# A two-layer trunk on one core: lead of the weight residue, place of a branch, order of the last expert

## The chip, the cores and the metric

One core of a Trainium2 chip runs the whole program. The metric is device time in microseconds (us) of one execution. PE is TensorE (matrix products), DVE is VectorE, ACT is ScalarE, POOL is GpSimd, SP is SyncE, whose queue starts the weight loads. PE's granted clock is printed as 1.00 (2.4 GHz) or 0.50 (1.2 GHz).

## The reference, cut to what matters

T = 264 tokens (a prompt of 256 and 8 samples), D = 1024, two layers, float32 in and out.

```
n = rmsnorm(h); z = n @ w_in          # 7 sections of 1024 columns
A = (causal conv of width 4 over x_lru -> recurrent unit, times gelu(y_lru)) @ w_a_out
B = (causal conv of width 3 over C * x_sc, times B) @ w_b_out
h += (sigmoid(m_a) * A + sigmoid(m_b) * B) @ w_o
h += swiglu(rmsnorm(h))               # layer 0
h += top-2-of-8 experts(rmsnorm(h))   # layer 1
h += sigmoid(rmsnorm(h) @ w_ple_gate) * (p @ w_ple_proj)
```

After both layers a final rmsnorm gives the output.

## The kernel before, in words

**Units.** A weight matrix passes in units of 1 MB (1024 rows by 256 columns): SP loads a unit into one of four slots of `raw`; ACT writes `wh`, its half-precision part (`hi(n)`, L986); DVE writes the rest, `wl` (`lo(n)`, L1431); PE makes 48 products of it (L546 to L548), and ACT takes the two sums out of PSUM (`evac`, L1030). PE starts unit n when `hi(n)` and `lo(n)` are done and the sums of unit n-2 have been taken out, since `acc` has two halves.

**Front of a mixer and of the FFN.** The first four units of the matrix (n0 to n0+3) run as `early_matrix` on `hx`, h times the gain before the norm's factor is known. `early_stats` (L616) sums the squares, ACT makes `std` and `var` (`stats`), and DVE makes the norm (L1530 to L1551). In a mixer DVE then goes four times through this loop:

```
for u in range(SEC):
    evacuated(n + u)
    xa[u] *= rstd                      # L1657, signals xa_scaled
    lo(n + u + 1 + LEAD)               # LEAD is 3
    vec_e.wait_ge(tap_ready, ...)
    conv(ua, xa, 4, row, bias, u)      # L1567, six instructions
```

ACT's own order beside it is `hi`, `evac`, `first_tap` for u = 1, 2, 3: `hi(n0+u+3)`, `evac(n0+u)`, `first_tap(u-1)`, and for the next section `hi(n0+7)`, a square, `evac(n0+4)`, `first_tap(3)`, then `hi(n0+8)`. `first_tap(u)` (L1138) waits for `xa_scaled` of u. In mixer 0 four copies to `pt` stand before `hi(n0+7)`, and a table load with a small exponential before `hi(n0+8)`. All orders are written out by hand; each engine works through its own.

**Experts.** Twelve 1 MB units `gate_up` for each expert come through a ring of six slots, six 1 MB pieces of the down product (`down`, L914, in float32) through one of five. `gather` (L844) collects at most 96 tokens (CAP) for an expert, `scatter` (L861, L862) puts them back. Tokens beyond 96 go through a branch, `with pe.If(spilled > 0)`, that PE, ACT and DVE reach between the routing and the first gather; with these inputs it is not taken.

**End.** After the last expert come ple(1) (gate matrix and embedding), the final norm, 24 transposes (L962) and the output.

Of the kernel before, what the change touches and what calls it, by code (L numbers as in the profile page):

```python
# [12 lines left out]
P = 128  # L13
# [78 lines left out]
def program(nc, a, o):  # L92

    ctx = ExitStack()
    with ctx:
# [68 lines left out]
        d_slot += [x[:].rearrange("p c t -> p (c t)")[:, 0:UNIT] for x in (xa, ub)]  # L164
        sq = sa
# [9 lines left out]
        yrows = w1_flat[:, 0:3 * D].rearrange("p (t n) -> p t n", t=3)  # L175
# [57 lines left out]
        h_out, h_ready, g16_ready = sem("h_out"), sem("h_ready"), sem("g16_ready")  # L233
# [17 lines left out]
        sp_ye, sp_sc, sp_h, sp_pass = sem("sp_ye"), sem("sp_sc"), sem("sp_h"), sem("sp_pass")  # L251
        y_out, old_out = sem("y_out"), sem("old_out")
# [9 lines left out]
        AX_VEC = 2  # L262
# [19 lines left out]
        AX_OUT = AX_NORM[-1]  # L282

# [4 lines left out]
        def _(sp):  # L288
# [24 lines left out]

            def mixer(l):
# [9 lines left out]
                matrix(a["w_a_out"][l], N_MIX[l] + 28)  # L324
                matrix(a["w_b_out"][l], N_MIX[l] + 32)
                matrix(a["w_o"][l], N_MIX[l] + 36)
# [16 lines left out]
            dn = a["moe_w_dn"][0].rearrange("e (c p) m -> p e c m", p=P)  # L343
# [17 lines left out]
            def load_dn(i):  # L361

                e, g = i // DN_U, i % DN_U
                if i < 2:
                    sp.wait_ge(xm_ready, 8)
                elif i == 2:
                    sp.wait_ge(aux_full, AX_ROUTED)
                elif i < D_SLOTS:
                    sp.wait_ge(fill_full[0], 1)
                else:  # L370
                    sp.wait_ge(dn_mm, i - D_SLOTS + 1)
                sp.dma_start(d_slot[i % D_SLOTS].rearrange("p (c m) -> p c m", c=2),
                             dn[:, e, 2 * g:2 * g + 2, :]).then_inc(d_loaded[i % D_SLOTS], 16)

# [10 lines left out]
            for i in range(2, D_SLOTS):  # L385
                load_dn(i)
# [22 lines left out]
        def _(pool):  # L409
# [30 lines left out]
            for l in range(LAYERS):  # L440
                pool.dma_start(prows[:, l, 0, :], a["p_prompt"][l, 0, 0:P, :]).then_inc(p_loaded, 16)
                pool.dma_start(prows[:, l, 1, :], a["p_prompt"][l, 0, P:2 * P, :]).then_inc(p_loaded, 16)
                pool.dma_start(prows[0:NSAMP, l, 2, :], a["p_sample"][l, :, 0, :]).then_inc(p_loaded, 16)
# [51 lines left out]
        def _(pe):  # L495
# [10 lines left out]
            def unit(n, slot, half, x, k_chunks, cols, x0=0, at=None, it=None, step=0,  # L506
# [35 lines left out]
                for m in range(cols // P):  # L542
                    bank = acc[:, 2 * half + m, 0:T]
                    for k in range(k_chunks):
# [6 lines left out]
                    if between and m == 0:  # L551
                        between()
                last.then_inc(unit_mm, 1)

            def early_unit(n, turn, between=None):
# [7 lines left out]
                for k in range(C):  # L563
# [11 lines left out]
                    if between and k == C - 3:  # L575
                        between()
                last.then_inc(unit_mm, 1)

            def early_matrix(n, turn, stats):

                early_unit(n, turn, early_stats if stats == 0 else None)
                for u in range(1, SEC):
                    unit(n + u, u, u % 2, hx, C, 256, between=early_stats if stats == u else None)
# [26 lines left out]
            def early_stats():  # L610
# [5 lines left out]
                nc.tensor.matmul(bank[:, 0:T], ones[:], sq[:, 0, :], start=True, stop=True).then_inc(aux_full, 1)  # L616
# [20 lines left out]
            def columns(bank, src, c):  # L637

                nc.tensor.transpose(bank[:, 0:P], src[:, 0, c * P:(c + 1) * P], ident[:])
                nc.tensor.transpose(bank[:, P:2 * P], src[:, 1, c * P:(c + 1) * P], ident[:])  # L640
                return nc.tensor.transpose(bank[:, SEQ:T], src[0:NSAMP, 2, c * P:(c + 1) * P], ident[0:NSAMP, 0:NSAMP])

            def samples_in_full():

                for c in range(C):
# [6 lines left out]
                    if c == 3:  # L652
                        small_rows()

            def small_rows():
                pe.wait_ge(const_ready, N_CONST)
                pe.wait_ge(small_loaded, 16 * len(ROWS))
# [8 lines left out]
            def embeddings():  # L666
                pe.wait_ge(p_loaded, 16 * (3 * LAYERS + 1))
                for l in range(LAYERS):
                    for c in range(PC):
                        columns(aux_bank(), prows[:, l], c).then_inc(aux_full, 1)  # L670

            pe.wait_ge(const_ready, N_FIRST)
            keep_warm(8)
            pe.wait_ge(x_loaded, 48)
            samples_in_full()
            pe.wait_ge(h_out, C)

            def mixer(l):
                n0 = N_MIX[l]
                early_matrix(n0, 2 * l, 0 if l else 1)  # L680
# [37 lines left out]
            early_matrix(N_GU, 1, 0)  # L718
# [60 lines left out]
            pe.wait_ge(aux_done, AX_POS)  # L779
            spilled = pe.value_load(flag[0:1, 0:1], min_val=0, max_val=1)  # L780
            pe.wait_ge(aux_done, AX_ROUTED)
            with pe.If(spilled > 0):

                with pe.Fori(0, SPILLS) as p:
                    with pe.Fori(0, NE) as e:
                        q = p * NE + e
                        pe.wait_ge(sp_sel, q + 1)
                        pe.wait_ge(sp_h, q * C + 1)
                        for c in range(C):
                            bank = aux[:, c // 4, (c % 4) * CAP:(c % 4 + 1) * CAP]  # L790
                            for i in range(6):
                                t, n = i // 2, TOK[i // 2][1]
                                nc.tensor.matmul(bank, nt[0:n, i % 2, t, c * P:(c + 1) * P], sel[0][0:n, t, :],
                                                 start=(i == 0), stop=(i == 5))
                        for t, (_, n) in enumerate(TOK):
                            last = nc.tensor.matmul(aux[0:CAP, 2, 0:2], sel[0][0:n, t, :], prs_e[0:n, t, :],
                                                    start=(t == 0), stop=(t == 2))
                        slots_by_token(aux[:, 3, :], sel[0]).then_inc(sp_gat, 1)
                        with pe.Fori(0, EC) as j:
                            pe.wait_ge(sp_x, q + 1)  # L800
                            pe.wait_ge(sp_w, (q * (EC + C) + j) * 32 + 32)
                            pe.wait_ge(sp_gu, q * EC + (j + 1))
                            for g in range(2):
                                for k in range(C):
                                    w = ow[:, g * 1024 + k * P:g * 1024 + (k + 1) * P]
                                    last = nc.tensor.matmul(acc[:, g, 0:CAP], w, xg_f[:, k, :], start=(k == 0),
                                                            stop=(k == C - 1))
                            last.then_inc(sp_used, 1)
                        with pe.Fori(0, C) as j:
                            pe.wait_ge(sp_hid, (q + 1) * EC + 1)  # L810
                            pe.wait_ge(sp_w, (q * (EC + C) + j) * 32 + (EC + 1) * 32)
                            for k in range(EC):
                                last = nc.tensor.matmul(acc[0:CAP, 2, 0:P], hid_f[:, k, :], ow[:, k * P:(k + 1) * P],
                                                        start=(k == 0), stop=(k == EC - 1))
                            last.then_inc(sp_used, 1)
                            pe.wait_ge(sp_ye, q * C + (j + 1))
                            pe.wait_ge(sp_h, q * C + (j + 1))
                            nc.tensor.matmul(acc[:, 3, 0:T], y_f[0:CAP, :], sel_f[0:CAP, :], start=True,
                                             stop=True).then_inc(sp_sc, 1)
                pe.wait_ge(sp_h, SPILLS * NE * C + 1)  # L820
            with pe.Else():
                pe.nop()

# [80 lines left out]
            def down(i):  # L904
# [6 lines left out]
                w = d_slot[i % D_SLOTS].rearrange("p (c m) -> p c m", c=2)  # L911
# [8 lines left out]

            for g in range(4):
                gather(0, g)
            by_token(0)
            for e in range(-1, NE):
# [18 lines left out]

            k = FILL["t", NE - 1, 0]
            pe.wait_ge(fill_done[k % 2], k // 2 + 1)
            pe.wait_ge(hid_e_ready, NE * BLOCKS)
            for c in range(C):
                if c >= 4:
                    pe.wait_ge(sc_done, c - 3)
                scatter_into(acc[:, c % 4, :], NE - 1, c).then_inc(sc_full, 1)  # L950
# [5 lines left out]
            norm_stats()  # L956
# [10 lines left out]
        def _(act):  # L967
# [81 lines left out]
            for name in ROWS:  # L1049
# [10 lines left out]
                act.dma_start(vrows[r:r + n, :], src).then_inc(small_loaded, 16)  # L1060
# [3 lines left out]
            def small_rows():  # L1064

                r_mix, r_ffn = v("norm_mix"), v("norm_ffn")
# [1055 lines left out]
```

## Time and profile before

| what | value |
|---|---|
| median of three runs | 1192.95 us (1192.92 to 1193.67) |
| the profiled execution | 1193.82 us, span of the trace 1192.1 us |
| PE busy | 1153.6 us |
| DVE busy | 875.0 us |
| ACT busy | 645.4 us |
| mean granted clock of PE | 0.987 |

The span runs from the first to the last instruction of the core; the execution's time is 1.7 us more. Busy times of engines overlap, so their sum says nothing; what counts is which engine waits and for whom.

### The profile page before, as it was taken

What the parts mean: (1) busy time and instruction counts of PE and PEld (TensorE: products, weight loads), DVE (VectorE), ACT (ScalarE), POOL (GpSimd) and SP (SyncE); (2) the same over time, 40 slices, a digit from 0 to 9 for tenths busy, and PEclk for the clock granted to TensorE, in tenths of its full rate; (3) what the DMA queues carried; (4) which work ended last, traced back from release to release, by engine and by line L of the source; (5) the groups of instructions that cost most, each with busy time, mean ns of one, the idle gap of its engine ahead of it and who ended that gap; (6) DMA issues with size and microseconds to landing.
All of it is one profiled execution on the core that took longest, in us unless ns stands there. A gap on an engine that the chain in (4) does not pass through costs nothing.

```text
span 1192.1 us, 27219 instructions
## 1 busy us (share of the span) xinstructions
PE 1153.6 (97%) x11887; PEld 928.4 (78%) x11887; DVE 875.0 (73%) x977; ACT 645.4 (54%) x664; POOL 26.8 (2%) x60
## 2 busy tenths in 40 slices
PE   6999999999999999999999996999999999999998
PEld 4888888888888888788888884877767767777466
DVE  4986896878766668995987766977686676866465
ACT  5665744466454446666564445855556455554242
POOL 4000001000000001000001000000000000000000
PEclk8999999999999999999999998999999999999999
DMA  9565566555665654366576546999999999999501
GB/s 282 171 221 201 176 212 205 189 177 177 211 197 190 207 183 158 121 210 213 163 229 198 179 177 253 381 408 398 375 393 372 390 382 370 407 374 333 185 1 37
DMA packets 171067, 289.30 MB, mean 243 GB/s; under 512 B 5195, under 2 KB 132187, under 8 KB 170954
## 3 DMA queue, kind: packets, MB, share of 16 engines
q1 hardware_dynamic: 169040, 283.20, 67.2%
q0 software_dynamic: 1728, 4.16, 1.1%
q8 instruction: 77, 1.26, 0.4%
q10 hardware_dynamic: 202, 0.51, 0.2%
q14 instruction: 20, 0.16, 0.0%
HBM read 286.53 MB, written 1.52 MB: 242 GB/s over the span
## 4 chain that ended last, share of the span: by engine, by line
PE 85%; DVE 9%; ACT 3%; issue 1%; DMA 1%; ACTq 0%; DVEq 0%
PE acc L546 15%; PE acc L548 14%; PE acc L547 14%; PE aux L914 14%; PE acc L901 5%; PE acc L899 5%; PE acc L900 5%; DVE wl L1431 2%; PE acc L538 2%; PE acc L531 2%; PE acc L532 2%; PE aux L844 1%; PE aux L712 1%; PE aux L690 1%; DVE xb L1551 1%
## 5 line engine op out<-in xcount | busy, mean ns | idle before, releaser
L546 PE MATMUL acc<-xn,wh 128*128 128x264 f16 x1280 | 354.0, 277 | 2.4 <-ACT xa L1030 0.9
L547 PE MATMUL acc<-xn,wh 128*128 128x264 f16 x1280 | 354.1, 277 | 0.0
L548 PE MATMUL acc<-xn,wl 128*128 128x264 f16 x1280 | 354.1, 277 | 0.0
L1431 DVE SCALAR_TENSOR_TENSOR wl<-raw,wh 128x2048 f16<-128x2048 f32 x124 | 283.4, 2289 | 93.4 <-ACT wh L986 93.1
L986 ACT ACTIVATE wh<-raw 128x2048 f16<-128x2048 f32 x124 | 235.6, 1903 | 0.0
L901 PE MATMUL acc<-ga,wl 128*128 128x96 f16 x1536 | 199.5, 206 | 0.6 <-issue 0.6
L900 PE MATMUL acc<-ga,wh 128*128 128x96 f16 x1536 | 199.5, 206 | 0.3 <-issue 0.3
L899 PE MATMUL acc<-ga,wh 128*128 128x96 f16 x1536 | 199.5, 206 | 0.0
L1437 DVE SCALAR_TENSOR_TENSOR wl<-raw,wh 128x2048 f16<-128x2048 f32 x64 | 144.3, 2288 | 58.9 <-ACT wh L995 58.9
L995 ACT ACTIVATE wh<-raw 128x2048 f16<-128x2048 f32 x64 | 122.1, 1911 | 100.8 <-PE acc L901 97.0
L900 PEld LDWEIGHTS acc<-ga,wh 128*128 128x128 f16 x1536 | 150.3, 98 | 7.8 <-issue 7.6
L899 PEld LDWEIGHTS acc<-ga,wh 128*128 128x128 f16 x1536 | 150.3, 98 | 7.1 <-issue 6.8
L901 PEld LDWEIGHTS acc<-ga,wl 128*128 128x128 f16 x1536 | 150.2, 98 | 0.4 <-issue 0.4
L546 PEld LDWEIGHTS acc<-xn,wh 128*128 128x128 f16 x1280 | 125.5, 98 | 22.2 <-issue 2.2
L547 PEld LDWEIGHTS acc<-xn,wh 128*128 128x128 f16 x1280 | 125.5, 98 | 19.2
L548 PEld LDWEIGHTS acc<-xn,wl 128*128 128x128 f16 x1280 | 125.5, 98 | 19.0
L1030 ACT ACTIVATE ot<-acc 128x528 f32<-128x528 f32 x47 | 28.7, 610 | 118.3 <-PE acc L548 91.4
L546 PE MATMUL acc<-ga,wh 128*128 128x264 f16 x240 | 66.3, 276 | 0.7 <-ACT sg L1030 0.7
L547 PE MATMUL acc<-ga,wh 128*128 128x264 f16 x240 | 66.2, 276 | 0.0
L548 PE MATMUL acc<-ga,wl 128*128 128x264 f16 x240 | 66.2, 276 | 0.0
L1437 DVE SCALAR_TENSOR_TENSOR wl<-sa,wh 128x2048 f16<-128x2048 f32 x16 | 36.7, 2292 | 31.1 <-ACT wh L995 31.1
L995 ACT ACTIVATE wh<-sa 128x2048 f16<-128x2048 f32 x16 | 30.6, 1912 | 25.1 <-PE acc L901 25.0
(306 smaller groups left out, 1735.7 us busy)
## 6 DMA issues: line engine op xcount, KB each, us to landing
raw<-in_moe_w_gu SPq DMA_DIRECT2D x64, 1024.0 KB, 10.4
raw<-in_w_in SPq DMA_DIRECT2D x56, 1024.0 KB, 5.1
raw<-in_ffn_w_gu SPq DMA_DIRECT2D x24, 1024.0 KB, 5.2
sa<-in_moe_w_gu SPq DMA_DIRECT2D x16, 1024.0 KB, 9.5
xb<-in_moe_w_gu SPq DMA_DIRECT2D x16, 1024.0 KB, 11.0
raw<-in_ffn_w_dn SPq DMA_DIRECT2D x12, 1024.0 KB, 5.1
ya<-in_moe_w_dn SPq DMA_DIRECT2D x10, 1024.0 KB, 7.6
sg<-in_moe_w_dn SPq DMA_DIRECT2D x10, 1024.0 KB, 7.3
```

Of the source, the lines that this page charges most:

```text
L546: nc.tensor.matmul(bank, hi, x[:, 0, x0 + k, :], start=(k == 0), stop=False)
L547: nc.tensor.matmul(bank, hi, x[:, 1, x0 + k, :], start=False, stop=False)
L548: last = nc.tensor.matmul(bank, lo, x[:, 0, x0 + k, :], start=False, stop=(k == k_chunks - 1))
L899: nc.tensor.matmul(bank, hi, x[:, 0, k, :], start=first, stop=False)
L900: nc.tensor.matmul(bank, hi, x[:, 1, k, :], start=False, stop=False)
L901: last = nc.tensor.matmul(bank, lo, x[:, 0, k, :], start=False, stop=end)
L914: last = nc.tensor.matmul(aux[0:CAP, 2 + half, :], hid_e[:, 2 * g + k, :], w[:, k, half * 512:(half + 1) * 512], start=(2 * g + k == 0), s ...
L986: nc.scalar.activation(wh[:, s, 0:size], raw_slot[s][:, 0:size], ACT.Copy, scale=WS).then_inc(hi_done, 1)
L995: nc.scalar.activation(wh[:, j % SLOTS, :], g_slot[j % G_SLOTS], ACT.Copy, scale=WS).then_inc(g_hi, 1)
L1030: nc.scalar.activation(dst, psum_ready(n), func, scale=scale).then_inc(evac_done, 1)
L1431: op(V.scalar_tensor_tensor(out=wl[:, s, 0:size], in0=raw_slot[s][:, 0:size], scalar=WS, in1=wh[:, s, 0:size], op0=ALU.mult, op1=ALU.subtr ...
L1437: op(V.scalar_tensor_tensor(out=wl[:, j % SLOTS, :], in0=g_slot[j % G_SLOTS], scalar=WS, in1=wh[:, j % SLOTS, :], op0=ALU.mult, op1=ALU.su ...
```

## The change

1. **Start.** The two `norm_mix` rows come on a semaphore of their own and are turned on PE first (`first_gains`); the other small rows (`small_rows`) move on PE and ACT from ahead of the first unit into the second early unit. The samples' embeddings are turned as a full block.
2. **Sums and lead.** `early_stats` moves, in the FFN and mixer 1, from the first early unit to the second; all three fronts now do it inside the second early unit. In both mixers DVE writes `lo(n0+4)` ahead of the norm, and each later `lo` of the first two sections stands one unit further ahead in DVE's order. ACT's order of `hi` and `first_tap` stays.
3. **Branch.** The branch for overflowing tokens moves on PE, ACT and DVE to between the last norm's sums and the output; what it must then compute again is added inside it. POOL keeps its own. The 18 filler products behind the last norm's sums go.
4. **Loads.** Pieces 3 and 4 of the first expert's down weights leave the place behind the gather and are loaded during mixer 1, behind `w_a_out` and `w_b_out`. The last piece (47) goes into a slot of the gate ring.
5. **Last expert.** Its down product runs first for columns 0 to 511 over all six pieces, then for 512 to 1023, with the scatter of the first four chunks in between.

```diff
-                    if between and k == C - 3:
-                        between()
...
+                        if between and (m, k) == (0, C // 2 - 1):
+                            between()
...
-                early_matrix(n0, 2 * l, 0 if l else 1)
+                early_matrix(n0, 2 * l, early_stats if l else first_stats)
...
-                    if u == 1 - l:
+                    if u == 1:
+                        if l == 0:
+                            small_rows()
                         stats()
...
-                if l == 0:
-                    lo(2)
-                    lambdas()
-                lo(n0 + LEAD)
+                if l == 0:
+                    lo(2)
+                lo(n0 + LEAD)
+                lo(n0 + LEAD + 1)
+                if l == 0:
+                    lambdas()
                 norm(v("norm_mix", l))
...
-                    lo(n + u + 1 + LEAD)
+                    lo(n + u + 2 + LEAD)
                     vec_e.wait_ge(tap_ready, SEC * l + u + 1)
                     conv(ua, xa, 4, row, bias, u)
...
-                    if u < SEC - 1:
-                        lo(n + u + 1 + LEAD)
+                    if u < SEC - 2:
+                        lo(n + u + 2 + LEAD)
...
-            pe.wait_ge(aux_done, AX_POS)
+            pe.wait_ge(aux_done, AX_ROUTED)
...
-            spilled = pe.value_load(flag[0:1, 0:1], min_val=0, max_val=1)
-            pe.wait_ge(aux_done, AX_ROUTED)
-            with pe.If(spilled > 0):
...
+            spilled = pe.value_load(flag[0:1, 0:1], min_val=0, max_val=1)
+            norm_stats(0)
+            with pe.If(spilled > 0):
...
+            down_half(0, range(2, DN_U))
...
+            down_half(1, range(2))
+            scatter_last(range(4))
+            down_half(1, range(2, DN_U))
+            scatter_last(range(4, C))
```

In the order of the instructions, three places matter.

DVE at the start of mixer 0: `sa` holds the squares, `wl` is written by `lo`, L1530 and L1642 are the norm's first instruction. Before:

```order
L1483 TENSOR_TENSOR sa<-sa 128x264 [waits dv]
L1431 SCALAR_TENSOR_TENSOR wl<-raw,wh 128x2048 [waits hi_done]
L1608 TENSOR_SCALAR hb<-vec 128x32 [waits aux_done]
L1611 SCALAR_TENSOR_TENSOR lam_a<-vec 128x16
L1431 SCALAR_TENSOR_TENSOR wl<-raw,wh 128x2048 [waits hi_done]
L1530 RECIPROCAL rstd<-std 128x264 [waits aux_done]
```

With the change:

```order
L1595 TENSOR_TENSOR rtmp<-sa 128x264 [waits dv]
L1543 SCALAR_TENSOR_TENSOR wl<-raw,wh 128x2048 [waits hi_done] x3
L1721 TENSOR_SCALAR hb<-vec 128x32 [waits aux_done]
L1724 SCALAR_TENSOR_TENSOR lam_a<-vec 128x16
L1642 RECIPROCAL rstd<-std 128x264 [waits aux_done]
```

Between the last sum and the norm stood `lo(2)` and `lo(3)`; now `lo(4)` is a third.

ACT behind the sums of mixer 0: the first two `wh` are `hi(3)` and `hi(4)`, L1138 and L1231 are `first_tap(0)`, the `wh` behind it is `hi(5)`. Before:

```order
L986 ACTIVATE wh<-raw 128x2048 [waits w_loaded3]
L986 ACTIVATE wh<-raw 128x2048 [waits unit_mm,w_loaded0]
L1014 ACTIVATE root<-eps 128x1
L1016 ACTIVATE std<-aux,eps 128x264 [waits aux_full]
L1017 ACTIVATE var<-aux,eps 128x264
L1030 ACTIVATE xa<-acc 128x2x264 [waits unit_mm]
L1025 ACTIVATE xn<-xb 128x528 [waits nf_ready] x4
L1138 ACTIVATE w<-xa,vec 128x256 [waits xa_scaled]
L1138 ACTIVATE w<-xa,vec 128x256
L986 ACTIVATE wh<-raw 128x2048 [waits unit_mm,w_loaded1]
```

With the change:

```order
L1078 ACTIVATE wh<-raw 128x2048 [waits w_loaded3]
L1078 ACTIVATE wh<-raw 128x2048 [waits unit_mm,w_loaded0]
...
L1164 ACTIVATE vec<-aux 128x4x125
L1106 ACTIVATE root<-eps 128x1
L1108 ACTIVATE std<-aux,eps 128x264 [waits aux_full]
L1109 ACTIVATE var<-aux,eps 128x264
L1122 ACTIVATE xa<-acc 128x2x264 [waits unit_mm]
L1117 ACTIVATE xn<-xb 128x528 [waits nf_ready] x4
L1231 ACTIVATE w<-xa,vec 128x256 [waits xa_scaled,aux_done]
L1231 ACTIVATE w<-xa,vec 128x256
L1078 ACTIVATE wh<-raw 128x2048 [waits unit_mm,w_loaded1]
```

The small rows' four copies (the last is shown) stand between `hi(4)` and the statistics; `hi(5)` still stands behind `first_tap(0)`, which waits for `xa_scaled`. DVE's write of `wl` behind its first scaling of `xa` was `lo(4)` and is `lo(5)`.

PE between the routing and the first gather (L844, L833): L605 and L625 are filler products. Before:

```order
L747 MATMUL aux<-identh,xn 8x128 x7
L605 MATMUL acc<-identh 128x512 x6
L780 TENSOR_LOAD flag [waits aux_done]
L780 ISA x2
L782 COMPARE_AND_BRANCH [waits aux_done]
L784 UNCONDITIONAL_BRANCH
...
L782 UNCONDITIONAL_BRANCH [waits sp_h]
L821 UNCONDITIONAL_BRANCH
L844 MATMUL aux<-ga,w 128x96 [waits sel_ready]
L844 MATMUL aux<-ga,w 128x96 x23
```

With the change:

```order
L780 MATMUL aux<-identh,xn 8x128 [waits aux_done]
L780 MATMUL aux<-identh,xn 8x128 x7
L625 MATMUL acc<-identh 128x512 x6
L833 MATMUL aux<-ga,w 128x96 [waits sel_ready,aux_done]
L833 MATMUL aux<-ga,w 128x96 x23
L833 MATMUL aux<-ga,w 128x96 [waits fill_done0]
```

The load of the flag and the branch around the body are gone from here; the gather follows the filler products directly.

## Rows read from the trace of the kernel before

**Rows 1.** The page, part 1: busy time, share of the span, instructions.

```profile
PE 1153.6 (97%) x11887; PEld 928.4 (78%) x11887; DVE 875.0 (73%) x977; ACT 645.4 (54%) x664; POOL 26.8 (2%) x60
```

**Rows 2.** Waits of PE over the whole span: us in total, times, longest.

```profile
PE aux L844 <- issue: 6.4, 1, 6.4
...
PE aux L616 <- DVE sa L1483: 3.4, 2, 2.1
...
PE acc L546 <- ACT sg L1030: 0.7, 1, 0.7
```

**Rows 3.** Timeline of VectorE, start of mixer 0: start, duration, line.

```profile
34.05 1.80 DVE L1530 RECIPROCAL rstd<-std 128x264 f32<-128x264 f32 x1
...
43.73 0.70 DVE L1657 TENSOR_TENSOR xa<-xa,rstd 128x528 f32<-128x528 f32 x1
44.35 2.28 DVE L1431 SCALAR_TENSOR_TENSOR wl<-raw,wh 128x2048 f16<-128x2048 f32 x1
46.55 2.71 DVE L1567 SCALAR_TENSOR_TENSOR w<-xa,vec,w 128x256 f32<-128x256 f32 x6
49.29 0.71 DVE L1657 TENSOR_TENSOR xa<-xa,rstd 128x528 f32<-128x528 f32 x1
```

**Rows 4.** Timeline of ScalarE, the same stretch.

```profile
44.47 1.09 ACT L1138 ACTIVATE w<-xa,vec 128x256 f32<-128x256 f32 x2 [1.94 <-DVE xa L1657]
45.47 1.89 ACT L986 ACTIVATE wh<-raw 128x2048 f16<-128x2048 f32 x1
47.27 0.59 ACT L1030 ACTIVATE xa<-acc 128x528 f32<-128x528 f32 x1
...
56.61 1.21 ACT L1129 ACTIVATE pt<-aux 128x264 f32<-128x264 f32 x4
...
62.29 1.28 ACT L1171 ACT_TABLE_LOAD   x1
```

**Rows 5.** Windows: busy time, granted clock, DMA share of four stretches.

```profile
73.30:254.00 180.70, 180.70 (x1576) 156.99 (x1577) 142.87 (x145) 98.94 (x98) 3.75 (x7) 1.00 0.63 204
508.30:551.50 43.20, 43.20 (x386) 37.59 (x385) 36.48 (x47) 27.99 (x27) 0.00 (x0) 1.00 0.64 204
734.40:741.20 6.80, 4.24 (x53) 4.24 (x54) 2.78 (x2) 1.49 (x4) 0.00 (x0) 0.50 0.96 345
741.30:1086.00 344.70, 342.12 (x5083) 256.89 (x5081) 247.05 (x218) 200.34 (x169) 0.00 (x0) 1.00 1.00 387
```

**Rows 6.** Timeline of VectorE, start of mixer 1.

```profile
491.14 1.80 DVE L1530 RECIPROCAL rstd<-std 128x264 f32<-128x264 f32 x1
...
500.83 0.70 DVE L1657 TENSOR_TENSOR xa<-xa,rstd 128x528 f32<-128x528 f32 x1
```

**Rows 7.** Timeline of all engines, from routing to the first expert.

```profile
729.91 1.00 ACT L1298 ACTIVATE w<-aux 8x1024 f16<-8x1024 f16 x1
731.61 1.17 DVE L1963 TENSOR_SCALAR ga<-iota,pos 128x96 f16<-128x96 f32 x6 [2.49 <-ACT w L1298]
...
736.96 4.02 PE L844 MATMUL aux<-ga,w 128*128 128x96 f16 x48 [6.39 <-issue]
...
741.28 0.21 PE L899 MATMUL acc<-ga,wh 128*128 128x96 f16 x1
```

**Rows 8.** Timeline of VectorE after the last expert.

```profile
1138.26 0.75 DVE L2043 SCALAR_TENSOR_TENSOR gb<-aux,csl,gb 96x512 f16<-96x512 f32 x1 [0.91 <-ACT gb L1400]
...
1145.54 0.71 DVE L1459 TENSOR_TENSOR sa<-h 128x528 f32<-128x528 f32 x1
```

**Rows 9.** Timeline of all engines, last norm and output.

```profile
1178.07 0.71 PE L627 MATMUL aux<-sa,ones 128*128 128x264 f32 x2 [0.55 <-DVE sa L1517]
...
1178.62 4.08 PE L605 MATMUL acc<-identh 128*128 128x512 f16 x18
...
1179.71 1.80 DVE L1530 RECIPROCAL rstd<-std 128x264 f32<-128x264 f32 x1 [1.69 <-ACT var L1017]
...
1184.71 4.50 PE L962 MATMUL aux<-ident,xb 128*128 128x128 f32 x24 [2.01 <-DVE xb L1551]
```

More of the change, by code:

```diff
@@ L282, in program @@
         AX_OUT = AX_NORM[-1]
+        SP_XN = 10
+        SP_GATE = [SP_XN + 4 * m for m in range(C + 1)]
+        SP_NF = SP_GATE[-1] + 8
         block = ctx.enter_context(nc.Block())
@@ L384, in _ @@
                 load_gu(j)
-            for i in range(2, D_SLOTS):
-                load_dn(i)
+            load_dn(2)
             for j in range(10, 20):
@@ L651, in samples_in_full, with first_gains @@
                     last.then_inc(x_turned, 1)
-                    if c == 3:
-                        small_rows()
+            def first_gains():
+                pe.wait_ge(gain_loaded, 16)
+                bank = aux_bank()
+                for c in range(C):
+                    last = nc.tensor.transpose(bank[:, c * LAYERS:(c + 1) * LAYERS], vrows[0:LAYERS, c * P:(c + 1) * P],
+                                               ident[0:LAYERS, 0:LAYERS])
+                last.then_inc(aux_full, 1)
             def small_rows():
                 pe.wait_ge(const_ready, N_CONST)
-                pe.wait_ge(small_loaded, 16 * len(ROWS))
+                pe.wait_ge(small_loaded, 16 * (len(ROWS) - 1))
                 for g in range(2):
@@ L669, in embeddings @@
                     for c in range(PC):
-                        columns(aux_bank(), prows[:, l], c).then_inc(aux_full, 1)
+                        bank = aux_bank()
+                        for t in range(3):
+                            last = nc.tensor.transpose(bank[:, t * P:(t + 1) * P], prows[:, l, t, c * P:(c + 1) * P],
+                                                       ident[:])
+                        last.then_inc(aux_full, 1)
             pe.wait_ge(const_ready, N_FIRST)
-            keep_warm(8)
+            keep_warm(6)
+            first_gains()
+            keep_warm(6)
             pe.wait_ge(x_loaded, 48)
@@ L919, in down, with down_half, scatter_last @@
                 last.then_inc(dn_mm, 1)
+            def down_half(half, pieces):
+                for g in pieces:
+                    i = (NE - 1) * DN_U + g
+                    if half == 0:
+                        if g == DN_U - 1:
+                            pe.wait_ge(last_loaded, 16)
+                        else:
+                            pe.wait_ge(d_loaded[i % D_SLOTS], 16 * (i // D_SLOTS + 1))
+                        pe.wait_ge(hid_e_ready, BLOCKS * (NE - 1) + g // 2 + 1)
+                        if g == 0:
+                            pe.wait_ge(ys_ready, 2 * (NE - 1))
+                    w = down_slot(i).rearrange("p (c m) -> p c m", c=2)
+                    for k in range(2):
+                        last = nc.tensor.matmul(aux[0:CAP, 2 + half, :], hid_e[:, 2 * g + k, :],
+                                                w[:, k, half * 512:(half + 1) * 512], start=(2 * g + k == 0),
+                                                stop=(2 * g + k == EC - 1))
+                    if half:
+                        last.then_inc(dn_mm, 1)
+                    elif g == DN_U - 1:
+                        last.then_inc(y_half, 1)
+            def scatter_last(chunks):
+                for c in chunks:
+                    if c >= 4:
+                        pe.wait_ge(sc_done, c - 3)
+                    scatter_into(acc[:, c % 4, :], NE - 1, c).then_inc(sc_full, 1)
             for g in range(4):
@@ L923, in _ @@
             by_token(0)
-            for e in range(-1, NE):
+            for e in range(-1, NE - 1):
                 for g in range(DN_U):
@@ L942, in _ @@
                         gather(e + 2, 3)
+            for g in range(2):
+                scatter(NE - 2, (4 * g, 4 * g + 1))
+                down_half(0, (g,))
+                scatter(NE - 2, (4 * g + 2, 4 * g + 3))
+            down_half(0, range(2, DN_U))
             k = FILL["t", NE - 1, 0]
@@ L957, in _ @@
+            with pe.Else():
+                pe.nop()
             for g in range(2):
@@ L1404, in _ @@
+            with act.Else():
+                act.nop()
             for g in range(2):
@@ L1523, in _, with norm @@
             norms = [0]
-            def norm(gain, split=True, scaled=None):
+            def norm(gain, split=True, scaled=None, src=h):
                 k = norms[0]
@@ L1784, in mixer @@
                     late = n + u + LEAD >= N_MOE
-                    if not late:
+                    if not late and (l or u < SEC - 1):
                         lo(n + u + LEAD)
@@ L2096 @@
+            with vec_e.Else():
+                vec_e.nop()
 _INS = ["x_prompt", "x_sample", "state_lru_h", "state_conv_a", "state_conv_b", "p_prompt", "p_sample", "norm_mix",
```

403 lines of the change are left out of this document (240 added, 163 removed).

## The prediction

> **What bounds the kernel now.** First the page: PE is busy for 1153.6 of 1192.1 us [rows 1], so the span is PE's own work and some 38 us in which it waits. The windows say that between the fronts it never waits: 180.70 of 180.70 us in mixer 0 behind its front, 43.20 of 43.20 behind the first units of mixer 1, 342.12 of 344.70 through seven experts [rows 5]. A change off PE is therefore worth exactly what it does to the few places where PE waits, or to the instant from which it runs without a gap again. The waits of PE name those places: 6.4 us ahead of the first gather, 3.4 us for the sums of squares in two fronts (2.1 the longer), 0.7 us for an eviction in the FFN's front [rows 2]. The experts are full on the other side as well: the DMA share there is 1.00 at 387 GB/s [rows 5].
>
> In a mixer's front the timeline of DVE is the one to read, since it is nearly without a hole: norm from 34.05, then the loop scaling, `lo`, convolution, scaling again [rows 3]. One round lasts from 44.43 (end of the first scaling) to 50.00 (end of the second), 5.57 us. PE needs about 5.4 us for a unit (48 products; 386 in 43.20 us, [rows 5]). The loop runs just at PE's pace. ACT is beside it: `first_tap` starts 0.04 us behind the scaling, the next `hi` follows it and ends at 47.36 [rows 4]. That `hi` is not waited for in the same round: DVE's `lo` at 44.35 [rows 3] takes a `wh` written long before.
>
> **Mixer 0: +11.6 us.** This is the largest term. The lead of `lo` grows by one unit, ACT's order doesn't follow. In round u DVE now wants `lo(n0+u+5)`; its `hi` stands on ACT behind `first_tap(u)`, and that waits for round u's scaling on DVE. Queued behind the waiting `lo` on DVE are the convolution, the next scaling, and through it ACT's next tap, `hi` and eviction. A round becomes a chain that crosses engines twice: scaling's end to the end of `hi`, 47.36 - 44.43 = 2.93 us [rows 3, 4]; `lo`, 2.28; from its end at 46.63 to the next scaling's end at 50.00, 3.37 [rows 3]. The sum is 8.6 us, 3.0 more than now.
>
> The first scaling ends 2.2 us later (one more `lo` ahead of the norm, 2.28 with a small overlap), at 46.6; the next ones at 55.2, 63.9 and, with the four copies to `pt` ahead of that round's `hi` (1.1, [rows 4]), 73.6. Evictions stand on ACT behind these `hi`, so PE gets units 5, 6 and 7 one round apart, about 59, 69 and 79. For unit 7: 73.6, tap 1.05, table load 1.28 and a small exponential 0.2, `hi` 1.85, a square and the eviction 1.1, some 0.3 to PE: 79.4. Unit 8 starts one unit later, at 84.9, and by then `lo(8)` is done (73.6 + 1.05 + 1.5 + 1.85 + 2.28 = 80.3). Before, PE runs without a gap from 73.3 [rows 5]. The difference is 11.6 us, and nothing behind gives it back, because PE has no wait there that could shrink.
>
> I cost the moved start (gains first, small rows later) at nothing: it takes work off ACT and PE, while the DVE chain through four `lo`, eight low halves and the folds sets when the norm starts. What is off ACT there was hidden behind the first weight load.
>
> **Mixer 1: +9.3 us.** The norm starts at 491.14, the first scaling ends at 501.53 [rows 6]. One `lo` more ahead of it: 503.8, then 512.4, 521.0, 529.6 (no copies here). Unit 7: 529.6 + 1.05 + 1.85 + 1.1 + 0.3 = 533.9, unit 8 at 539.3. Before, PE runs without a gap from 508.3, where unit 4 starts [rows 5], so unit 8 starts at 508.3 + 4 x 5.4 = 530.0. That the sums no longer hold up PE (2.1 us, [rows 2]) helps nobody: DVE sets the pace.
>
> **Clock behind the new waits: +2.4 us.** PE will wait some 3 to 5 us ahead of units 5, 6 and 7 in both mixers. The trace has one such case in full: after the 6.4 us wait the granted clock is 0.50 for 734.40 to 741.20 (1.2 GHz), and the 48 gather products take 4.02 us [rows 5, 7]. Work at half speed costs time only in unit 7, since the others are waited for anyway: between 0 and 2.7 us (a whole unit) for each mixer. I take 1.2, below the middle, since these waits are shorter than 6.4.
>
> **FFN's front: -2.1 us.** No convolution loop follows here. The wait for the sums (3.4 - 2.1 = 1.3) and the eviction that stood behind the norm's halves on ACT (0.7, [rows 2]) both go, with 0.1 of restart; the norm comes one `lo` later but still ahead of the fourth unit's end.
>
> **Start of the experts: -6.6 us.** The gather's 6.39 us of idle is `issue`: no engine is late, the instruction itself isn't there [rows 7]. The one-hot matrices start at 731.61 behind DVE's own passage of the branch; without it they can start when the positions are there, about when ACT turns to its last rows (729.91), and PE's gather when those are done, 730.91. From 736.96 to 730.95 is 6.0 us. With PE busy until then the gather may also run at full clock, 4.3 us (736.96 to 741.28) shrinking by up to 1.2. The bounds are 0 (the wait has another cause) and 7.2. The DMA queue, full through the experts, must come along: 2 MB less stand in it here, 5.4 us at 387 GB/s, and the transfers that wait for PE's progress start earlier by the gain itself. I take 6.6.
>
> The Trainium skill ("Runtime: NRT & Kernel Launch", section "Instruction fetch mechanics") says that a taken branch to a target outside the two fetched blocks forces a fetch before execution goes on. The trace agrees as far as it goes: 6.39 us of `issue` right behind the branch [rows 7]. By that rule the moved branch costs the same again at the end, about 6 us if nothing covers it.
>
> **Last expert: -2.1 us.** Columns 0 to 511 are summed before the other half begins, so the first eviction, residue and four chunks of scatter fall among PE's remaining products. DVE's eight additions, four squares and folds that run from 1138.26 to 1146.25 [rows 8] start 2.1 us earlier; the four last chunks, still behind the last product, keep the rest. Bounds 0 and -5 (half of that stretch).
>
> **Branch at the end: 0.** PE passes it after the last sums (1178.07 + 0.71). With the same 6.4 us it is ready at 1185.2; the transposes start at 1184.71 today because DVE's norm (from 1179.71) delivers then [rows 9]. Cover 5.9 us, price 6.4; the filler products that go (4.08) were hidden too. ACT's jump has the same cover, DVE's stands behind its last work. Bounds 0 to +2; I take 0.
>
> **Sum.** 11.6 + 9.3 + 2.4 - 2.1 - 6.6 - 2.1 = +12.5. The profiled execution took 1193.82 us (span 1192.10, 1.7 around it), 0.9 above the median of 1192.95; the change is counted from the median: 1205.4, said as 1205. Waits that I took as fixed (0.3 to PE, overlaps) err by a few tenths for each round, so 1201 to 1209 for this case alone.
>
> **Rivals.**
> 1. *PE's lead swallows the longer rounds* (faster). `lo` stands one unit further ahead, so PE meets each residue one unit later. If the longer round cost nothing, -2.1 - 6.6 - 2.1 leaves 1182. It decides at a round of 5.4 us, PE's unit. Against it: not only `lo` is late, the eviction that frees PE's half of `acc` stands behind the same tap and `hi`, and it has no lead. 0.09.
> 2. *The branch's wait only moves.* The gather still finds no instruction, or DMA at 1.00 holds the experts where they were: no 6.6, so 1212. For it: the DMA share; against it: 2 MB fewer in that queue. 0.11.
> 3. *The branch at the end isn't covered* because the larger body makes the fetch longer than 6.4 us on PE or ACT: each us beyond 5.9 counts, +3 gives 1208. 0.10.
>    The Trainium skill's rule on fetched blocks, named above, speaks for the price; it says nothing of the cover.
> 4. *The start gains.* If the first `hi` was held by the small rows and not by its load, everything starts up to 4 us earlier: 1201. 0.08, since its load and the rows end together.
> 5. *Gains and losses cancel* (half of the rounds' cost hidden): 1192 to 1195. 0.03.
>
> **The numbers.** My case has 0.59. The range 1198 to 1211 holds it, rivals 3 and 4 and the lower part of 2; rivals 1 and 5 and the rest of 2 stay outside. Faster by over 0.2% (2.4 us, about what a measurement of this kernel can tell): 0.09 + a little, 0.10. Within it 0.03. Slower 0.87.
>
> **What would show it.** In both mixers DVE's `lo` waits 2.9 us for ACT's `wh` in each of four rounds, scalings stand 8.6 us apart, and PE shows waits of 3 to 5 us for ACT's evictions ahead of units 5, 6 and 7. PE runs without a gap from about 85 and 550 (539.3 + 12.8 - 2.1). The first gather follows the filler products within 1 us. Scalings 5.6 us apart would make the prediction wrong, and so would a hole ahead of the first gather or 5 us of PE wait behind the last sums.

## The result, and the profile after

The changed kernel takes 1206.9 us (median; 1205.31 to 1208.81), the kernel before 1192.95 (1192.92 to 1193.67); a further run of it, of 1819.89 us, is left out as a slow one. The ratio is 1.0116, 95% interval 1.0092 to 1.0139: slower by 1.2%, with 1205 forecast. The profiled execution of after has a span of 1203.8 us, 11.7 more than before.

The waits of PE over the whole span of after (us in total, times, longest), to be held against [rows 2]:

```profile
PE acc L568 <- ACT ya L1122: 12.8, 4, 4.7
PE acc L589 <- issue: 9.1, 1, 9.1
PE acc L568 <- ACT xa L1122: 9.0, 4, 3.2
PE aux L1054 <- DVE xb L1663: 5.9, 1, 5.9
...
PE aux L833 <- issue: 0.2, 1, 0.2
```

The 6.4 us of `issue` ahead of the gather and the 3.4 us for the sums are gone. In their place stand 21.8 us in which PE waits for ACT to take sums out (`ya`, `xa`): eight waits, four in each mixer's front, the longest 4.7. The wait of 5.9 us for `xb` is the last norm, where the branch now stands. The 9.1 us ahead of L589 is the start: PE has nothing to do until the first weight unit has come and ACT has made its `wh` and `ga` of it. Before, the small rows stood in that stretch and split it.

The timeline of DVE in the front of mixer 0 after the change, the same loop as in [rows 3]:

```profile
48.01 0.70 DVE L1772 TENSOR_TENSOR xa<-xa,rstd 128x528 f32<-128x528 f32 x1
51.74 2.29 DVE L1543 SCALAR_TENSOR_TENSOR wl<-raw,wh 128x2048 f16<-128x2048 f32 x1 [3.02 <-ACT wh L1078]
53.95 2.71 DVE L1679 SCALAR_TENSOR_TENSOR w<-xa,vec,w 128x256 f32<-128x256 f32 x6
56.69 0.71 DVE L1772 TENSOR_TENSOR xa<-xa,rstd 128x528 f32<-128x528 f32 x1
60.35 2.29 DVE L1543 SCALAR_TENSOR_TENSOR wl<-raw,wh 128x2048 f16<-128x2048 f32 x1 [2.96 <-ACT wh L1078]
...
65.30 0.71 DVE L1772 TENSOR_TENSOR xa<-xa,rstd 128x528 f32<-128x528 f32 x1
```

The timeline of ACT beside it, as in [rows 4]:

```profile
48.81 1.09 ACT L1231 ACTIVATE w<-xa,vec 128x256 f32<-128x256 f32 x2 [2.01 <-DVE xa L1772]
49.81 1.89 ACT L1078 ACTIVATE wh<-raw 128x2048 f16<-128x2048 f32 x1
51.61 0.59 ACT L1122 ACTIVATE xa<-acc 128x528 f32<-128x528 f32 x1
57.43 1.09 ACT L1231 ACTIVATE w<-xa,vec 128x256 f32<-128x256 f32 x2 [5.23 <-DVE xa L1772]
58.43 1.90 ACT L1078 ACTIVATE wh<-raw 128x2048 f16<-128x2048 f32 x1
```

Each `wl` now starts 0.04 us behind the end of ACT's `wh` and has waited 3.0 us for it (4.1 in the round with the copies to `pt`); ACT's `wh` starts when `first_tap` ends, and `first_tap` has waited 5.2 us for DVE's scaling (2.0 in the first round). Neither engine is busy all the time and each waits for the other. The scalings end at 48.72, 57.39, 66.01 and 75.73, which is 8.67, 8.62 and, with the copies to `pt`, 9.72 apart (forecast 8.6, 8.6, 9.7; before 5.57). In mixer 1 they stand 8.68, 8.62 and 8.62 apart.

PE's units in mixer 0 as windows of after, one for each of units 4 to 7 (length; busy time of PE, weight loads, DVE, ACT, POOL; granted clock, DMA share, GB/s):

```profile
52.50:59.80 7.30, 7.23 (x48) 5.39 (x48) 4.79 (x8) 2.37 (x3) 0.00 (x0) 0.77 0.45 145
61.00:66.70 5.70, 5.56 (x48) 4.62 (x48) 4.91 (x8) 0.65 (x2) 0.00 (x0) 1.00 0.48 157
71.20:78.30 7.10, 7.00 (x48) 5.34 (x48) 4.43 (x8) 2.50 (x5) 0.00 (x0) 0.78 0.45 148
81.40:88.50 7.10, 7.07 (x50) 5.57 (x51) 6.58 (x22) 4.38 (x4) 0.00 (x0) 0.78 0.44 148
```

Between the windows PE stands still. Three of the four units run partly at the lower level (0.77 and 0.78 on average), so they take 7.0 to 7.2 us instead of 5.56. What units 4 to 6 lose so only shortens the wait ahead of the next unit; what unit 7 loses moves the rest.

The gather of after, PE alone, against the 736.96 row of [rows 7], and the start of the first gate unit:

```profile
752.33 2.45 PE L833 MATMUL aux<-ga,w 128*128 128x96 f16 x48
...
755.07 0.20 PE L888 MATMUL acc<-ga,wh 128*128 128x96 f16 x1
```

48 products take 2.45 us (4.02 before) and start as the filler products end. The end of the program, against [rows 9]:

```profile
1189.40 0.71 PE L652 MATMUL aux<-sa,ones 128*128 128x264 f32 x2 [0.55 <-DVE sa L1629]
...
1191.03 1.80 DVE L1642 RECIPROCAL rstd<-std 128x264 f32<-128x264 f32 x1 [1.69 <-ACT var L1109]
...
1196.03 5.08 PE L1054 MATMUL aux<-ident,xb 128*128 128x128 f32 x24 [5.92 <-DVE xb L1663]
```

From the last sums to the first transpose it is 1190.11 to 1196.03, 5.92 us; before it was 1178.78 to 1184.71, 5.93. The jump of PE past the body lengthens nothing there.

From one place of the program to the next, after against before in the profiled executions:

| stretch | before | after | difference | forecast |
|---|---|---|---|---|
| start to ACT's first `wh` | 17.24 | 19.32 | +2.1 | 0 |
| first `wh` to the FFN's first early product | 236.83 | 249.79 | +13.0 | +12.8 (11.6 and 1.2) |
| FFN's front | 24.41 | 22.04 | -2.4 | -2.1 |
| mixer 1, first early product to `w_o` | 206.89 | 216.34 | +9.5 | +10.5 (9.3 and 1.2) |
| `w_o` to the first gate unit | 52.26 | 43.93 | -8.3 | -6.6 |
| experts, first to last gate unit | 368.34 | 367.91 | -0.4 | 0 |
| last expert, to the sums behind it | 37.84 | 35.82 | -2.0 | -2.1 |
| last sums to the end | 13.36 | 13.72 | +0.4 | 0 |

The two stretches left out, the FFN behind its front (203.65) and the last embedding layer (31.3), are equal. The differences make 11.9 with rounding, 11.7 from the spans. The 2.1 us of the first row are not the change's: the experiment on the start below shows that the landing of the first load varies by more. Without them the stretches make 9.6, against 12.5 forecast.

### The profile page after: what moved, and what is told of

Same layout as the page of the kernel before. It is cut to its first block, busy times and chain, and to the rows that moved or that the text cites. A ratio compares the mean times of both kernels' runs of the same rounds, so it can differ in the third digit from the quotient of the medians.

```text
span 1203.8 us, 27229 instructions
## 1 busy us (share of the span) xinstructions
PE 1151.6 (96%) x11891; PEld 926.4 (77%) x11891; DVE 875.7 (73%) x978; ACT 645.4 (54%) x663; POOL 26.7 (2%) x60
## 4 chain that ended last, share of the span: by engine, by line
PE 87%; DVE 7%; ACT 3%; DMA 1%; issue 1%; SPq 0%; DVEq 0%; ACTq 0%
PE acc L568 15%; PE acc L569 15%; PE acc L570 15%; PE aux L903 12%; PE acc L888 5%; PE acc L890 5%; PE acc L889 5%; DVE wl L1543 2%; PE aux L924 2%; PE acc L554 2%; PE acc L560 2%; PE acc L553 2%; DMA raw<-in_w_in 1%; PE aux L833 1%; ACT wh L1078 1%; PE aux L745 1%
## 5 line engine op out<-in xcount | busy, mean ns | idle before, releaser
L568 PE MATMUL acc<-xn,wh 128*128 128x264 f16 x1280 | 356.9, 279 | 21.8 <-ACT ya L1122 12.8
```

The source lines that it names most:

```text
L568: nc.tensor.matmul(bank, hi, x[:, 0, x0 + k, :], start=(k == 0), stop=False)
```

## The experiments

Each was timed beside the kernel before on its own chip, where that took 1195.3 to 1196.2 us (medians); ratios to it are therefore the better measure.

**The lead put back (changed kernel).** Everything of the change but DVE's lead.

```diff
-                lo(n0 + LEAD + 1)
...
-                    lo(n + u + 2 + LEAD)
+                    lo(n + u + 1 + LEAD)
...
-                    if u < SEC - 2:
-                        lo(n + u + 2 + LEAD)
+                    if u < SEC - 1:
+                        lo(n + u + 1 + LEAD)
```

> The changed kernel with DVE's lead as before in both mixers: one write of wl less ahead of the norm, each later one a unit nearer, everything else of the change kept. Theory (the longer rounds across DVE and ACT are the loss): scalings 5.6 us apart again, PE without its waits ahead of units 5 to 7, -12.9 in mixer 0 and -9.3 in mixer 1, so about 1184.5 us, which is below the kernel before too. Rival (only the one more write ahead of each norm costs): -4.4, about 1202. Rival (the loss lies at the start or in the clock): no change, 1207.

1184.29 us, ratio 0.9909 (0.9895 to 0.9923). The timeline of DVE in the front of mixer 0 of this kernel:

```profile
45.96 0.70 DVE L1771 TENSOR_TENSOR xa<-xa,rstd 128x528 f32<-128x528 f32 x1
46.58 2.28 DVE L1543 SCALAR_TENSOR_TENSOR wl<-raw,wh 128x2048 f16<-128x2048 f32 x1
...
51.52 0.71 DVE L1771 TENSOR_TENSOR xa<-xa,rstd 128x528 f32<-128x528 f32 x1
```

The scalings end 5.57 us apart again. First `wh` to the FFN takes 237.6 us (12.2 less), mixer 1 206.87 (9.5 less). These few lines are the whole loss, and without them the change is a gain of 0.9%. The rival of 4.4 us is far off.

**ACT's lead put forward too.** DVE's lead stays, `hi` goes one unit ahead.

```diff
-                        hi(n0 + u + LEAD)
+                        hi(n0 + u + LEAD + (1 if u > 1 else 0))
...
                     if u:
+                        if u == 1:
+                            hi(n0 + LEAD + 2)
                         first_tap(u - 1)
...
-                    hi(n + u + LEAD)
+                    if u < SEC - 1:
+                        hi(n + u + LEAD + 1)
```

> The changed kernel with its lead on DVE kept, and ACT's writes of wh put one unit ahead as well, so that the next one stands before first_tap and not behind it. Theory (the chain scaling, tap, wh, wl is the loss, not the lead): scalings 5.6 us apart, PE's waits of 3 to 5 us gone; the 2.2 us of one more write ahead of each norm stay, so 22 - 4.4 = 17.6 less, about 1189 us. Rival (a lead of one more unit is bad by itself, through slots or through PE): no gain, 1203 to 1207.

1185.39 us, ratio 0.9913 (0.9898 to 0.9928). The timeline of DVE in the front of mixer 0 of this kernel:

```profile
47.64 0.70 DVE L1775 TENSOR_TENSOR xa<-xa,rstd 128x528 f32<-128x528 f32 x1
48.26 2.29 DVE L1546 SCALAR_TENSOR_TENSOR wl<-raw,wh 128x2048 f16<-128x2048 f32 x1
50.47 2.71 DVE L1682 SCALAR_TENSOR_TENSOR w<-xa,vec,w 128x256 f32<-128x256 f32 x6
53.21 0.71 DVE L1775 TENSOR_TENSOR xa<-xa,rstd 128x528 f32<-128x528 f32 x1
...
58.78 0.71 DVE L1775 TENSOR_TENSOR xa<-xa,rstd 128x528 f32<-128x528 f32 x1
```

With the same unit's `wl` behind each scaling as in the changed kernel, nothing is waited for and a round takes 5.57 us. So the lead is harmless by itself: what cost was `hi` behind the tap. It came out 4 us better than expected, level with the lead put back. I had charged 2.2 us in each mixer for the one more write ahead of the norm. Against the kernel above the norm starts only 1.5 us later in mixer 0 (from the first `wh`) and 1.0 in mixer 1 (from the first early product); the rest of the 2.2 stands in the kernel above too, so it comes with the other parts of the change. And of these 1.5 and 1.0 only 0.4 and 0.6 us are left where the stretches end. In mixer 0 the traces show where it is given back: PE waits longer ahead of unit 4 (3.0 us, 1.5 in the kernel above), but of that kernel's three later waits of 1.6, 0.4 and 0.9 us only one of 0.4 is left.

**The lead alone, in one mixer (kernel before).**

```diff
                 if l == 0:
                     lo(2)
+                lo(n0 + LEAD)
+                if l == 0:
+                    lo(n0 + LEAD + 1)
                     lambdas()
-                lo(n0 + LEAD)
...
-                    lo(n + u + 1 + LEAD)
+                    lo(n + u + 1 + LEAD + (1 - l))
...
-                    if u < SEC - 1:
-                        lo(n + u + 1 + LEAD)
+                    if u < SEC - 1 - (1 - l):
+                        lo(n + u + 1 + LEAD + (1 - l))
```

> The kernel before with DVE's lead of one more unit in mixer 0 alone: one more write of wl ahead of the norm and each later one a unit further. Theory (the longer rounds): scalings 8.6 us apart, PE's three waits, +12.8 us with 1.2 for the clock, ratio about 1.0107. Rival (one more write ahead of the norm only): +2.2, ratio 1.002.

1208.82 us, ratio 1.0106 (1.009 to 1.0123). First `wh` to the FFN: 249.16 us against 236.83, +12.3. The waits of PE in this kernel:

```profile
PE acc L546 <- ACT ya L1030: 6.9, 2, 4.7
...
PE aux L844 <- issue: 5.8, 1, 5.8
...
PE acc L546 <- ACT xa L1030: 4.1, 2, 2.6
```

Without the rest of the change the same waits for ACT appear (11.0 us in four), beside the gather's `issue` that is still there. Unit 7 ran at full clock here, so the 12.3 us hold nothing of the clock term.

**No branch (kernel before).** The load of the flag and the branch are taken out of PE, ACT and DVE.

```diff
-            pe.wait_ge(aux_done, AX_POS)
-            spilled = pe.value_load(flag[0:1, 0:1], min_val=0, max_val=1)
             pe.wait_ge(aux_done, AX_ROUTED)
-            with pe.If(spilled > 0):
...
-            with pe.Else():
-                pe.nop()
```

> The kernel before without the branch for overflowing tokens on PE, ACT and DVE; handling of more than 96 tokens for an expert is left out, loads as before. Theory (the wait ahead of the first gather is the branch): the gather follows the filler products within 1 us, -8 us, ratio about 0.993. Rival one (the instruction isn't there for another reason): 0. Rival two (the full queue holds the experts where they were): -2 to -4.

1189.26 us, ratio 0.9938 (0.992 to 0.9957), 7 us less. The timeline of PE at the gather:

```profile
732.58 0.60 PE L605 MATMUL acc<-identh 128*128 128x512 f16 x2
733.01 2.45 PE L800 MATMUL aux<-ga,w 128*128 128x96 f16 x48
```

No `issue` is left, and from `w_o` to the first gate unit it is 43.93 us, exactly as in the changed kernel. The branch is the 8.3 us. Here the loads of pieces 3 and 4 still stand behind the gather, and the experts take 370.16 us instead of 368.34. Kernels below whose experts are the same text differ by 2.2 us in this stretch (367.1 and 369.3), so of rival two at most these 1.8 us are there.

**Pieces 3 and 4 loaded behind the gather again (changed kernel).**

```diff
-                    sp.wait_ge(st_ready, LAYERS)
+                    sp.wait_ge(fill_full[0], 1)
...
-                if l:
-                    load_dn(3)
...
-                if l:
-                    load_dn(4)
...
-            load_dn(2)
+            for i in range(2, D_SLOTS):
+                load_dn(i)
```

> The changed kernel with pieces 3 and 4 of the down weights loaded behind the gather again, the rest kept. Theory (the start of the experts gains only because 2 MB left the full queue there): the experts run 3 to 5 us late, 1210 to 1212 us. Rival (PE has enough units ahead in its ring, the branch alone was the cost): 0, within 1 us of the change.

1207.1 us, ratio 1.0091 (1.0072 to 1.0109): no loss that this series shows. The experts take 368.84 us, 0.9 more than in the trace of after and 0.1 less than in the changed kernel without the branch below. My reason for the loads, that the gain needs 2 MB less in the queue, falls: at most 1 to 2 us hang on it. That the ring has enough units ahead, as the rival says, would explain this; it was not looked at by itself.

**No branch at the end (changed kernel).** The branch is left out on PE, ACT and DVE, as above.

> The changed kernel without the branch for overflowing tokens on PE, ACT and DVE (POOL's stays); the handling of more than 96 tokens for an expert is left out. Theory (its jump is covered by DVE's norm): 0, within 0.7 us of the change, 1206 to 1207. Rival (the larger body's fetch stands on the path): 2 us or more less.

1205.71 us, ratio 1.0079 (1.0065 to 1.0092). The timeline of PE at the end:

```profile
1190.78 0.71 PE L652 MATMUL aux<-sa,ones 128*128 128x264 f32 x2 [0.55 <-DVE sa L1517]
1197.42 4.77 PE L985 MATMUL aux<-ident,xb 128*128 128x128 f32 x24 [5.93 <-DVE xb L1551]
```

The wait ahead of the transposes is 5.93 us without the branch and 5.92 with it, and both end with DVE's `xb`. The branch is covered. The medians differ by 1.2 us, on two chips and with first loads that landed at different times; what decides is the wait in the traces.

The traces also show what goes on behind the branch. The DMA queues that carry instructions, in the kernel with the branch, from 1190.1 to 1196 us, between the last sums and the transposes:

```profile
q8 instruction: 2, 0.03, 2.1%
q14 instruction: 1, 0.01, 0.4%
```

In the kernel without it no packet of any queue moves in that stretch (1191.4 to 1197.4). So instructions are loaded behind the branch, here under the cover of the norm. The rows do not say for which engine, nor how much of the 6 us at the gather is this load.

**The last expert in the old order (changed kernel).** Both column halves piece by piece, then the whole scatter.

```diff
-            down_half(0, range(2, DN_U))
+            down_last(range(2, DN_U))
...
-            down_half(1, range(2))
-            scatter_last(range(4))
-            down_half(1, range(2, DN_U))
-            scatter_last(range(4, C))
+            scatter_last(range(C))
```

> The changed kernel with the last expert's down product in the old order (both halves of the columns piece by piece), the rest kept. Theory: the 2.1 us that the halves save come back, about 1209 us, last sums 2 us later behind the last product. Rival (the halves hide nothing, the gain lies elsewhere): no change.

1209.37 us, ratio 1.0115 (1.0099 to 1.013). From the last gate unit to the sums it takes 37.85 us (before 37.84, after 35.82): the 2.0 us are the halves.

**The old start, with the lead put back.** The small rows go ahead of the first unit again on PE and ACT.

```diff
-            keep_warm(6)
-            first_gains()
-            keep_warm(6)
+            keep_warm(8)
...
                     last.then_inc(x_turned, 1)
+                    if c == 3:
+                        small_rows()
```

> The changed kernel with DVE's lead as before and with the start as before too (small rows ahead of the first unit on PE and ACT). Theory (the first weights land 1.5 to 2 us later by the way the new start spreads its work): -1.5 to -2 against the kernel with the lead alone put back, ratio to the kernel before about 0.989. Rival (the landing of the first weights varies by itself): 0, ratio 0.991.

1184.69 us, ratio 0.9905 (0.9889 to 0.9921), against 1184.29 and 0.9909 with the new start: the same. The new start gains nothing. ACT's first `wh` starts at 18.22 here; in the two kernels with the old start above it starts at 20.11 and 19.93, in before at 17.24. So the 2.1 us by which it was late in the trace of after are the first load's own spread.

**POOL's first transfers held back (changed kernel, lead put back).** POOL waits for a landed weight unit ahead of its loads of embeddings, router and gate blocks: for the third unit, or only the first.

```diff
+            pool.wait_ge(w_loaded[2], 16)
             for l in range(LAYERS):
                 pool.dma_start(prows[:, l, 0, :], a["p_prompt"][l, 0, 0:P, :]).then_inc(p_loaded, 16)
```

> The changed kernel with DVE's lead as before, and POOL's first transfers (embeddings, router, gate blocks, old states, 1.3 MB) held until the third weight unit has landed. Theory (the first unit lands at 17 to 20 us because POOL's queue takes half of the DMA time): it lands at about 13, the norm of mixer 0 starts about 5 us earlier, 1179 us, and the runs spread less than 3 us. Rival (the first load is slow by itself, or the low halves on DVE set the pace): 0 to -1, 1183 to 1184.

> The same with POOL's transfers held until the first weight unit has landed only. Theory: as the other for the first unit, but units two to four share the queue again, so 0 to 2 us more, 1179 to 1181. Rival: as there, 1183 to 1184.

1178.95 us (1177.89 to 1179.47), ratio 0.9862 (0.9847 to 0.9878), for the third unit; 1182.71, ratio 0.9898 (0.9885 to 0.9912), for the first. The DMA queues from 9 to 17 us (packets, MB, share of the 16 engines), first of the kernel before, where the queue at the top is POOL's, the next the weights' and the last ACT's:

```profile
q0 software_dynamic: 438, 1.00, 52.2%
q1 hardware_dynamic: 640, 0.64, 38.9%
q10 hardware_dynamic: 132, 0.36, 16.8%
```

and of the kernel that waits for the third unit:

```profile
q1 hardware_dynamic: 2015, 2.03, 88.1%
q10 hardware_dynamic: 149, 0.40, 20.9%
```

The weights get 38.9% of the engines' time in the one and 88.1% in the other; 0.64 MB against 2.03. The first `wh` and the `wh` of unit 1 of that kernel:

```profile
14.12 1.91 ACT L1079 ACTIVATE wh<-raw 128x2048 f16<-128x2048 f32 x1 [2.09 <-DMA raw<-in_w_in]
...
17.56 1.90 ACT L1079 ACTIVATE wh<-raw 128x2048 f16<-128x2048 f32 x1
```

The first unit is used at 14.12 instead of 17 to 20, and the norm of mixer 0 starts at 31.61 (36.27 in the kernel with the lead put back, where POOL's transfers go first). Held for one unit only, the later units meet POOL's queue: the fourth lands at 29.0 and not 23.1, and the norm starts at 36.13. The time is 1.7 us above the 1179 to 1181 that I had expected. Both versions are faster than the kernel before and the changed one; they hold the change's other parts.

The Trainium skill ("DMA: Bandwidth & Descriptors", section "Queues, rings and completion order") says that each DMA engine takes turns between the queues that have work for it. The trace agrees: POOL's 1.00 MB has 52.2% of the time, SP's queue 38.9%.

**The changed kernel again.**

> The changed kernel itself, beside the others on this chip. Theory (the landing of the first unit differs from run to run, and so does which unit the half clock falls on): ratio 1.010 to 1.012 to the kernel before, with the first write of wh between 17 and 20 us. Rival (its two levels of time belong to the change): runs at two levels 3 us apart, while the kernel before keeps to one.

1206.55 us (1205.04 to 1207.98), ratio 1.0097 (1.0082 to 1.0112). Its first `wh` starts at 18.02, and its five runs lie spread over 3 us, not at two levels. The windows of PE's units 5 and 7 in mixer 1 of this execution:

```profile
527.00:536.00 9.00, 7.23 (x48) 5.48 (x48) 5.93 (x9) 3.77 (x6) 0.00 (x0) 0.81 0.38 118
...
545.10:552.00 6.90, 6.62 (x47) 5.19 (x48) 6.55 (x16) 4.64 (x5) 0.00 (x0) 0.77 0.46 152
```

Here unit 7 runs at 0.77 and mixer 1 takes 217.7 us; in the trace of after it ran at full clock and mixer 1 took 216.34. That is the clock term, 0 or 1.4 us by execution: of the five traces of kernels with this lead in both mixers two have 216.3 in mixer 1 and three 217.7. The end of the program in this execution, against the 1196.03 row above:

```profile
1197.47 4.19 PE L1054 MATMUL aux<-ident,xb 128*128 128x128 f32 x24 [5.92 <-DVE xb L1663]
```

The same 24 transposes took 5.08 us in the first trace of this kernel.

## Why the prediction was right

The direction, the mechanism and the size came out, but the near hit of the sum (11.7 between the traces, 12.5 forecast) is in part luck: the first load came 2.1 us late in this execution, and that made up for terms that were 2.9 us too high in all. Where both kernels ran side by side (the last experiment) the difference is 11.3 us.

- *Mixer 0, +11.6, and mixer 1, +9.3.* The chain scaling, tap, `hi`, `lo`, convolution was right to 0.1 us for each round (8.62 to 8.68, forecast as 8.6), and taking that edit back alone gives some 22 us (12.2 and 9.5 in the traces). Rival 1 (PE's lead swallows it) is refuted: all eight waits are for evictions behind `hi`. They are four in each mixer, and not three, and 1.3 to 4.7 us long, not 3 to 5: unit 4 waits too (3.2 us), and a unit at the lower clock shortens the wait of the next. The parts fit less well than their sum. The 2.2 us by which the first scaling is later are not the one more `lo` alone: with the lead put back 0.7 of them in mixer 0 and 1.3 in mixer 1 are still there. And in the kernel with the lead alone mixer 0 lost 12.3 us with unit 7 at full clock, 0.7 more than my 11.6.
- *Clock, +2.4.* Unit 7 ran at 0.78 in mixer 0 and at full clock in mixer 1: about 1.4 and 0, against twice 1.2. In the second trace of the same kernel it ran at the lower clock in both. Which unit the lower level falls on changes from run to run.
- *FFN's front, -2.1:* -2.4, from the traces of before and after; no run took this part back alone. DVE's lead is one unit longer there too, which the list of the change leaves out, and PE is busy for 22.00 of 22.00 us (269.1 to 291.1), so there it does no harm; ACT has no tap in that front.
- *Start of the experts, -6.6.* The mechanism was right, the term was too small: 8.3, which is above my upper bound of 7.2. I had the gather's gain at full clock as at most 1.2 us, from 4.3 between the first gather and the first gate unit; that stretch now takes 2.74, so it was 1.6. Counted from `w_o` the gather itself comes 6.75 us earlier, where I had 6.0. And the DMA queue, in view of which I stayed below the bound, matters by 0 to 2 us in two experiments. The Trainium skill's rule on fetched blocks ("Runtime: NRT & Kernel Launch", "Instruction fetch mechanics") fits: without the branch the wait of `issue` is gone, and at the end of the program instructions are loaded behind the branch and not in the kernel without it. The covered price at the end can't be read; it is at most the cover, 5.9 us, less than the 6.4 that I had put against it.
- *Last expert, -2.1:* -2.0, and +2.0 when taken back.
- *Branch at the end, 0:* 0 for the wait. The 24 transposes take 5.08 us instead of 4.50 [rows 9], but 4.19 in the second trace of this kernel and 4.4 to 5.4 in those of the other kernels that end without filler products, so that difference is the execution's and not the change's.
- *The start, 0.* The new start is 0.7 us longer from the first `wh` to the FFN (237.6 against 236.9 with the old one), and its time does not differ. Rival 4 fell: the load holds the first `wh`. What I had not seen is that this load spreads over 3 us, and why.

## What to carry to other kernels

When two engines hand work to each other in rounds, the lead of one may be raised only together with the place of its partner's instruction: check for each wait whether what it waits for stands, on the other engine, behind something that waits for this round. Such a loop shows as two engines that wait for each other in turn with neither full. A branch whose body is skipped still costs its passage (5.8 and 6.4 us of idle PE in two traces here), so it belongs where another engine's chain covers it. And the first load of a program is worth a look at every queue that runs beside it.

## What the runs showed of the hardware that was not expected

The same 1 MB load, issued at 2.49 us, was ready for use between 17.2 and 20.0 us in eleven traces with POOL's queue beside it (whose packets move from 9.0 to 9.8 us on), whatever the start of the kernel looked like, and at 14.1 in two traces without. That spread is as wide as the 3 us between runs of one kernel here, but it does not make all of it: of the two traces of the changed kernel the one with the later landing (19.3 against 18.0) has the shorter span (1203.8 against 1204.8). And units of PE that follow a wait of 1.3 to 4.7 us in a mixer's front ran at the lower clock in some executions and not in others, at the same place of the program.
